# Two unused pads of 64 bytes around the weight slots of a two-layer kernel

**Profiler page.** One profiled execution on the slowest core, in us unless ns is written; L12 is line 12 of the kernel. 1 busy time (PEld: TensorE's weight loads), 2 busy tenths in 40 slices (PEclk: granted clock), 3 DMA queues, 4 the chain that ended last, 5 costly groups with the idle time before them and its releaser, 6 DMA issues.

```text
span 2667.0 us, 34884 instructions
## 1 busy us (share of the span) xinstructions
PE 2588.1 (97%) x14276; PEld 2048.9 (77%) x14276; DVE 1649.1 (62%) x2139; ACT 1142.8 (43%) x1688; POOL 162.1 (6%) x290
## 2 busy tenths in 40 slices
PE   7999999999999999999999999999999999999999
PEld 6878777666877866778888878888876788888777
DVE  4374553444344355874987767756667799963854
ACT  5462222343433445553455455344478722234131
POOL 0111210000100000100121100000000000000000
PEclk9999999999999999999999999999999999999999
DMA  4413321200323211661343478863211111113341
GB/s 167 141 59 67 58 44 58 66 33 32 115 67 110 65 37 55 211 244 48 119 168 137 162 252 302 272 224 127 82 40 52 55 64 57 58 52 115 110 172 50
DMA packets 104574, 289.74 MB, mean 109 GB/s; under 512 B 11240, under 2 KB 16136, under 8 KB 104416
## 3 DMA queue, kind: packets, MB, share of 16 engines
q1 hardware_dynamic: 81120, 208.01, 23.1%
q0 software_dynamic: 23296, 79.51, 9.2%
HBM read 225.54 MB, written 61.93 MB: 108 GB/s over the span
## 4 chain that ended last, share of the span: by engine, by line
PE 42%; DVE 5%; ACT 2%; DMA 1%; issue 1%; DVEq 0%; SPq 0%; ACTq 0%
PE psum L319 17%; PE psum L3580 16%; PE psum L3876 3%; PE psum L5255 2%; PE psum L368 1%; DMA weights_raw_second<-in_w_mlp_back 1%; PE psum L384 0%; DVE pool_arena L4982 0%; PE psum L3934 0%; DVE lru_convolved L4454 0%; PE psum L4537 0%; PE psum L4331 0%; DMA weights_raw<-in_gain_rows 0%; ACT lru_gated_input L4374 0%; DVE weights_parts L286 0%
## 5 line engine op out<-in xcount | busy, mean ns | idle before, releaser
L319 PE MATMUL psum<-mixer_in,weights_parts 128*128 128x512 f32 x2016 | 468.1, 393 | 2.2 <-DVE weights_parts L286 2.2
L319 PEld LDWEIGHTS psum<-mixer_in,weights_parts 128*128 128x128 f32 x2016 | 377.1, 188 | 93.8 <-issue 9.7
L514 PE MATMUL psum<-hidden,weights_parts 128*128 128x512 f32 x1536 | 405.0, 411 | 6.1 <-ACT early_gate L537 5.3
L514 PEld LDWEIGHTS psum<-hidden,weights_parts 128*128 128x128 f32 x1536 | 284.8, 192 | 82.0 <-issue 15.3
L3580 PE MATMUL psum<-mixer_in,weights_parts 128*128 128x512 f32 x1104 | 255.5, 391 | 0.0
L286 DVE TENSOR_TENSOR weights_parts<-weights_raw,weights_parts 128x1024 fp32r<-128x1024 f32 (+2 forms) x110 | 107.4, 977 | 237.2 <-ACT weights_parts L268 237.1
L319 PE MATMUL psum<-hidden,weights_parts 128*128 128x512 f32 x1104 | 253.5, 391 | 0.0
L3580 PE MATMUL psum<-mlp_in,weights_parts 128*128 128x512 f32 x1080 | 250.9, 392 | 1.3 <-DVE weights_parts L3430 1.2
L3580 PEld LDWEIGHTS psum<-mixer_in,weights_parts 128*128 128x128 f32 x1104 | 207.3, 188 | 45.4
L319 PEld LDWEIGHTS psum<-hidden,weights_parts 128*128 128x128 f32 x1104 | 207.3, 188 | 45.5 <-issue 0.2
L3580 PEld LDWEIGHTS psum<-mlp_in,weights_parts 128*128 128x128 f32 x1080 | 202.5, 188 | 47.0 <-DVE weights_parts L3430 2.9
(11 more groups left out here) (569 smaller groups left out, 4065.0 us busy)
## 6 DMA issues: line engine op xcount, KB each, us to landing
weights_raw<-in_w_in SPq DMA_DIRECT2D x69, 512.0 KB, 3.6
hidden_sums_scratch<-y POOLq DMA_DIRECT2D x84, 256.0 KB, 2.7
weights_raw<-in_w_gate SPq DMA_DIRECT2D x32, 512.0 KB, 3.7
gate_scratch<-early_gate SPq DMA_DIRECT2D x64, 256.0 KB, 2.2
gate<-gate_scratch POOLq DMA_DIRECT2D x32, 512.0 KB, 4.4
weights_raw<-in_w_mlp_back SPq DMA_DIRECT2D x30, 512.0 KB, 5.4
weights_raw_second<-in_w_mlp_back SPq DMA_DIRECT2D x30, 512.0 KB, 4.4
mod_weights<-in_mod_w POOLq DMA_DIRECT2D x48, 256.0 KB, 3.9
```

The lines of the kernel that those rows point to most:

```text
L319: mm = nc.tensor.matmul(c.psum[:, bank + h, 0:cols], c.parts[:, s, wp, at], moving(k, xp, h), start=(n < halves), stop=(n >= halves * (3 * ...
L514: mm = nc.tensor.matmul(c.psum[:, bank, :], c.parts[:, s, wp, at], self.hidden[:, k, xp, h * HALF:(h + 1) * HALF], start=(k == 0 and n == ...
```

**Timings so far.**

| what | value |
|---|---|
| timed runs | 2668.07 to 2668.28 us |
| span of the profiled execution | 2667.0 us (the record has no other time of that execution) |
| TensorE busy | 2588.1 us, 97% |
| VectorE busy | 1649.1 us, 62% |
| ScalarE busy | 1142.8 us, 43% |
| mean granted TensorE clock | 0.995 of full speed |
| bytes moved by DMA | 289.74 MB, 109 GB/s |

**Computes.**

```python
def hybrid_layer(x, ...):                      # first layer
    proj = rms_norm(x) @ w_in                  # 1024 x 3004
    branches = delta_rule, latent attention, gated linear attention, forgetting attention
    merged = sum(sigmoid(h @ w_gate[i] + b_gate[i]) * (branches[i] @ w_branch_up[i]))
    x = x + rms_norm(merged @ w_out)
    u = relu(rms_norm(x) @ w_mlp_in)           # 1024 x 4096
    return x + rms_norm((u * u) @ w_mlp_out)

def second_block(x, c, ctx, ...):              # second layer
    h = rms_norm_2(x) * (1 + scale) + shift    # from mod_w and c
    proj = h @ w_in                            # 1024 x 5632, eleven slots of 512
    cat = recurrence, gated convolution, GLU convolution, grid pooling (each 512 wide, gated)
    return rms_norm_2(x + gate * (cat @ w_out))
```

**Modification.** A tile of 16 float32 per partition (64 bytes) is allocated in front of the two weight tiles and another one behind them. Nothing reads or writes the pads. By the description of the change, the weight slots then begin at 64 modulo 128 bytes in their partition, like the activation tiles; all later tiles on the left side lie 128 bytes higher than before.

```diff
         self.sb("right_tiles_at_64_bytes", [P, 8], side="right")
+        self.sb("left_weights_at_64_bytes", [P, 16])
         self.raw = self.sb("weights_raw", [P, 2, WK * P])
         self.parts = self.sb("weights_parts", [P, 2, 2, WK * P], F32R)
+        self.sb("left_tiles_at_128_bytes", [P, 16])
         self.psum = ctx.enter_context(nc.psum_tensor("psum", [P, 8, HALF], F32))
```

**After the run.** The kernel needs nearly the same time, 0.38% more.

The kernel took 2681.21 us (median of 7 runs, 2674.82 to 2682.81) against 2668.25 us before (7 runs, 2667.65 to 2675.66). The ratio is 1.0038 with a 95% interval of 1.0029 to 1.0047, so the change costs about 10 us (0.0038 x 2668.25). The two medians lie 13.0 us apart, and the runs of either kernel spread over 8 us. The profiled execution took 2682.45 us and has a span of 2680.5 us.

What follows compares the result with a forecast made beforehand. The prediction took TensorE, busy for 97% of the span, to bound the kernel. Its terms summed to 0 to 2 us of 2668, giving 2667.8 us, 8 times in 10 between 2659 and 2677.

Steps and rivals of the forecast that it cites:

- the stationary side: Weight tiles as stationary operand in most TensorE products: expected 0 change from their new place.
- the products by rows: Three products with mlp_in moving over mixer_in, taken to show the new places already: 24 matmuls in 5.46 us, 227.5 ns each.
- the 227 ns of the stream over the slots: Mixer's input projection, weights stationary: TensorE never idle, 220 matmuls in 50 us, 227 ns each.
- only the two weight tiles: Claim that only the speed of engines or DMA reading and writing weights_raw and weights_parts can change.
- the left tiles' 128 bytes: Every later left tile moves by 128 bytes, said to leave its place modulo 128 bytes as it was.
- the switch to another tile: Reason offered for 233 ns in short runs moving from the slots; 6 ns won back on 3 x 96 matmuls: 1.7 us.
- The way to slower that it named: Generic product: a load from 64 bytes costs each full-rate matmul 6 ns, 44 us, 2712 us; slower by over 0.2%: 0.20.
- The 93.3 and 107.4 us: ScalarE's cast and VectorE's subtraction in all, said to run beside the matmuls, ending at most a few us of waits.
- about 7,400: Count of weight-stationary matmuls in the generic product, used to size the slower case at 44 us.

**Why the prediction of no change was wrong.**

**The cause.** Most matmuls of this kernel stream an activation tile (hidden and mlp_in, allocated on the left side, or mixer_in, on the right) over weights that were loaded from the slots, and the next load runs while a matmul streams: in 50 us without a break between matmuls the loads were busy for 41.39 us. In this kernel the spacing of full-rate 128x512 matmuls depends on the distance between the moving and the stationary operand in their partition, modulo 256 bytes: 227 to 228 ns at 0, 229 to 230 at 64, 232 to 233 at 128 and 192. Before the change hidden, mlp_in and mixer_in all stood 64 bytes from the slots. The change moved the slots by 64 and the left tiles by 128, so that hidden and mlp_in came to distance 128 (4.7 us more on 1104 matmuls, 4.2 us more on 1080) and mixer_in to distance 0 (2.5 us less on 2016, 2.1 us less on 1104). hidden in the stage that interleaves gates with other work paid 5.1 us more on its 1536, and mlp_in over mixer_in 1.5 us on 288. These six groups add up to 10.9 us more: 2681.21 us against 2668.25, ratio 1.0038. The proof is in the pads: with 64 bytes in front and 192 behind, all these distances are 0 and the kernel took 2652.59 us; with 192 in front and 64 behind, every weight-stationary distance is 128 and it took 2695.76 us. Same instructions, same bytes moved, 43 us apart.

**What was right.** TensorE bounds the kernel, the change adds no instruction, wait or transfer, and what could change was the speed of reading. VectorE and ScalarE stayed at their busy times to 0.5 us. The weight loads kept their 188 ns.

**The step that failed.** The prediction put the cost on the stationary side at 0 and the whole sum at 0 to 2 us; it was about 10. Its reason was that the products by rows show the new places already, because there mlp_in moves over mixer_in, "both at 64 by the words of the change", at 227.5 ns, which it held to be the 227 ns of the stream over the slots. Both halves of that comparison fail. It took the places modulo 128 from the description and did not work out the addresses. By the allocation these two tiles were both at 192 modulo 256, distance 0; after the change mlp_in stood at 64 and mixer_in at 192, and that very product went to 233 ns. So the row that was read as the state after the change was not it: afterwards hidden and mlp_in are at 128 from the slots, and only mixer_in is at 0. And the 227 ns of the stream over the slots were 50 us divided by the 220 matmuls that ran in them, although the first had started earlier and the last ended later. The timeline of that stretch before the change:

```profile
2109.68 50.54 PE L319 MATMUL psum<-mixer_in,weights_parts 128*128 128x512 f32 x220
```

The last of these matmuls, recorded at about 0.39 us, starts 50.15 us after the first, which makes 219 spacings of 229.0 ns. The two rates that were read as equal differed by 1.5 ns before anything was changed: distance 64 against distance 0.

**A limit that was too narrow.** The prediction let only the two weight tiles be read at another speed. mlp_in over mixer_in reads neither of them, and its spacing went from 227.9 to 232.9 ns.

**A shift that was put down as harmless.** The prediction let the left tiles' 128 bytes pass because they leave the place modulo 128 as it was. The loss comes from that shift: with a pad of 128 bytes behind the slots and none in front, the slots did not move at all and the kernel took 2689.90 us, ratio 1.0070. The front pad alone gave 2665.32 us, ratio 0.9982.

**A hint that was explained away.** Matmuls with the slots as moving operand over mixer_in ran at 233 ns against 227.5 beside them, and this was put down to the switch to another tile. They were at distance 192. In the change the same short runs, with the same switches, are at distance 0, and the mean of these matmuls went from 233.3 to 228.0 ns from start to start. With the front pad alone they are at distance 0 too and took 230.6 ns, so that the distance does not account for this small group in full.

**The way to slower that it named** was that a load from 64 bytes costs 6 ns in every product, 2712 us. A cost of about that size exists, 3.5 ns between distance 64 and 128 and 5 to 6 between 0 and 128, but it belongs to the pair of operands: the same slots at the same place serve mixer_in at 227.0 ns and hidden at 232.9.

**Two figures that were read too small.** The 93.3 and 107.4 us that stood for the casts and subtractions "in all" are those of one line each; all that write `weights_parts` are busy for 239.8 and 272.0 us. And 8064 full-rate matmuls have their weights from the slots, not about 7,400. Neither decided anything here.

**What pages say.** The Trainium skill, "TensorE: Matmul & The Clock Gate", section "Back-to-back issue gap", says that in a stream of loads and matmuls the spacing is set by both. The traces agree in so far as the places of both operands count. That section gives about 131 ns for a sustained stream of matmuls of 512 columns, and its formula for the isolated gap gives 216 ns at full clock, an estimate from that page; the lowest group mean in these runs is 226.7 ns, above both, and the measurement decides. The Trainium skill, "SBUF — State Buffer", section "A bandwidth-pool intuition that's wrong (but worth ruling out)", gives TensorE a second, independent read port for the loads. No run here shows the ports; what the traces show is that the place of the loaded tile is not without effect on the stream, 227 against 233 ns by the distance alone.

**What stays open.** How the memory brings this about is not visible: only start times show it, and the loads' recorded lengths do not. The step of 64 bytes is the finest that was tried. Within a group the single spacings scatter: with mixer_in over the slots, 2924 of 3118 were 226 or 227 ns at distance 0, while 226, 229, 231 and 232 ns all occur hundreds of times at 64. What else sorts them is not known. The profiled pair lies 13.5 us apart in span and the ratio says 10 us; the granted clock was 0.995 on average in the one and 0.993 in the other, and the runs of the change themselves went from 2674.82 us at 0.995 to 2682.81 at 0.993. To four digits the traces have 0.9948 and 0.9934; by these the time lost to the clock was 13.9 us of the span before and 17.8 us after, an estimate, which leaves about 10 us for the layout. The clock alone does not make the difference: at 0.995 the kernel before took 2667.52 to 2671.41 us in five runs, and the change took 2674.82 in its one. Whether the layout has a part in the clock is not settled; the kernel with all distances 0 was profiled at 0.993 too.

**What to carry to other kernels.**

When a TensorE-bound kernel streams full-rate float32r matmuls with a load for each, work out the address of every moving and stationary tile and look at their difference modulo 256 bytes; here 0 was best and 128 or 192 cost 5 to 6 ns of 227. That another kernel has the same levels is not shown. A pad must be judged by every pair that it moves: a small tile in front shifts all later tiles, and a gain in one product can be a loss in a bigger one. Read the busy time of a group divided by its count, before and after, before believing that a run with the same instructions is the same work. Read a rate from start to start, and not from the number of matmuls that touch a window: that count hid 2 ns here.

**What had not been expected of the hardware.**

Unused bytes moved the time of this kernel from 2652.59 us to 2695.76 us, 1.6%. The dependence is on modulo 256 and not 128 (hidden over the slots: 229.4 ns at distance 64 and 233.3 at 192; mixer_in over the slots: 227.0 at 0 and 232.5 at 128), and it is not symmetric: with hidden over the slots, 64 bytes ahead cost 1.5 ns against distance 0 (229.4 against 227.9), and 64 bytes behind, which is 192, cost 5.4 (233.3).
